# A hybrid encoder on one core: the second token tile of the mixing stage is turned by VectorE and scratch memory

## The chip, the cores and the metric

The kernel runs on one core of a Trainium2 chip. The time is device microseconds (us) of one execution. Before the change the median of three runs is 874.73 us (874.49 to 876.22).

## What is computed

The input x has 256 tokens of 1024 channels. Each of two layers does this, all in float32:

```
x = x + 0.5 * swiglu_1(rmsnorm(x))
p = rmsnorm(x) @ W_in                      # 1792 columns: U 512, V 512, Q 512, K 128, V' 128
a = gelu(u) * (W_s @ rmsnorm(gelu(v)) + b) # gating over 128 positions, 4 groups
o = attention(rmsnorm(q), rmsnorm(k), v')  # 8 q heads, 2 kv heads of 64, window 128, bias, sink
x = x + concat(a, o) @ W_out
x = x + 0.5 * swiglu_2(rmsnorm(x))
```

The tokens form two tiles of 128, called t = 0 and t = 1. A float32 product is made of three matmuls of rounded parts (hi by hi, hi by lo, lo by hi), so ScalarE (ACT) rounds each weight unit to `w_hi` and VectorE (DVE) makes the rest, `w_lo`. The word split below means this pair of steps.

## The kernel before, in words

Every engine has a program written out by hand, and the engines meet at semaphores only; no scheduler moves anything. Weights come in units of 1 MB (128 partitions x 2048), each as two DMAs that SP issues, into five raw buffers; a raw buffer is loaded anew when the `w_lo` of the unit that lay in it is made. SP's DMAs go out in program order, all on one queue (q1 in the profile); GpSimd (POOL) issues its own on another (q0).

A matmul needs x with channels on partitions, so after each update of x (`residual`) the two tiles must be turned. There are two ways in the kernel. By PE: `transpose_x` (L1791) turns a tile by eight 128 x 128 transposes into PSUM, DVE multiplies the gain in (`take_xg`, L1361), ACT rounds (`take_xT`, L904), DVE makes the rest (`take_xT_lo`, L1367). By a trip: DVE turns 32 x 32 blocks inside `residual` (L1339, one half of the channels at a time, counted by `x_turned`), SP stores each half to scratch memory `x_rows` (L585), waits for it, and loads it back in four DMAs per half with the blocks in their places (L590); then DVE multiplies the gain in (L1349), ACT rounds (L898), DVE makes the rest (L1353). Before the change the trip serves tile 1 ahead of three of the four SwiGLU stages; the mixing stage turns both tiles on PE.

The mixing stage on PE, before the change: KV of tile 0, `transpose_x` of tile 1, Q0 of tile 0, KV of tile 1, Q1 of tile 0, fill k0, Q0 of tile 1, fill k1, Q1 of tile 1, fill q0, V0 of tile 0, scores 0, V1 of tile 0, and so on. Q0 and Q1 are the two halves of the contraction for q (channels 0 to 511 and 512 to 1023), V0, V1, U0, U1 likewise; KV has both. A fill (L2027) is PE's turning of the normed k or q of a tile; scores r (L2039 to L2041) are four heads of one tile. After scores 0 the softmax runs in four rounds: `biased` on DVE (L1579), `exps` on ACT, `normalise` on DVE (L1611), `probs_T` on PE (L2057), `weighted` on PE (L2071), with splits of weight units between them on DVE.

The relative bias of attention is loaded by POOL from scratch memory in eight DMAs (L770, `xc<-bias_rows`), each released when PE has used a given weight unit, since the bias lies in a buffer of the SwiGLU stage.

Of the kernel before, what the change touches and what calls it, by code (L numbers as in the profile page):

```python
# [18 lines left out]
ACT = mybir.ActivationFunctionType  # L19
# [203 lines left out]

FILLS = ["k0", "k1", "q0", "q1", "p0a", "p0b", "p1a", "p1b", "p2a", "p2b", "p3a", "p3b"]
ROW_HALVES = (slice(0, 64), slice(64, 128))
# [3 lines left out]
TAKEN = ["KV0", "KV1", "Q0", "Q1", "V0", "V1", "U0", "U1"]  # L229
NORMED = ["K0", "K1", "Q0", "Q1", "V0", "V1"]  # L230


def encoder(nc, x, ffn1_norm, ffn1_w_in, ffn1_w_out, mix_norm, w_mix_in, sgu_norm, sgu_w, sgu_b,
# [26 lines left out]
    with ExitStack() as ctx:  # L260
# [181 lines left out]
        def n_xT_psum(L, q, t, half):  # L442

            before = {(0, 0): 0, (0, 1): 4, (0, 2): 8, (0, 3): 10, (1, 1): 12, (1, 2): 16}
            return before[L, q] + 2 * t + half + 1

        def n_trip(L, f):

            return 2 * L + f - 1

# [19 lines left out]
        def _(sp):  # L470
# [122 lines left out]
            def ffn_weights(s, after):  # L593
# [107 lines left out]
        def _(pool):  # L701
# [53 lines left out]
            for L in range(DEPTH):  # L755
# [19 lines left out]
                for t in range(2):  # L775
                    norm(L, f"Q{t}", 4 + 8 * t, NH, HD)
# [10 lines left out]
        def _(act):  # L787
# [323 lines left out]
            for L in range(DEPTH):  # L1111
# [13 lines left out]
                take(L, "Q0", qs[:, 0, :], ACT.Copy, MIX_A)  # L1125
                take_squares(L, "Q0", MIX_A)
                evacuate(L, "k0", kT_hi[:, :, 0:P], 2 * P, gcur[:, G_K:G_K + 1])
                evacuate(L, "k1", kT_hi[:, :, P:2 * P], 2 * P, gcur[:, G_K:G_K + 1])
                evacuate(L, "q0", qT_hi[:, 0, :, :], 512, gcur[:, G_Q:G_Q + 1])
                take(L, "Q1", qs[:, 1, :], ACT.Copy, MIX_A)  # L1130
# [33 lines left out]
        def _(dve):  # L1164
# [139 lines left out]
            def residual(L, ph, t):  # L1304
# [13 lines left out]
                for half in range(2):  # L1318
# [12 lines left out]
                    if t == 1 and half == 1 and ph != 1:  # L1331
# [4 lines left out]
                                             op0=ALU.mult, op1=ALU.add).then_inc(x_new, 1)  # L1336
                    if t == 1 and (ph == 1 or (ph == 2 and L < DEPTH - 1)):
                        dve.wait_ge(x_new, n_x_new(L, ph, 1, half))
                        dve.transpose(x_turns[:, half, :].rearrange("p (g k n) -> p g k n", g=4, k=4),  # L1339
                                      xh.rearrange("p (k g n) -> p g k n", g=4, k=4)).then_inc(x_turned, 1)  # L1340

            def take_xT_back(L, q):

                g0 = {0: 2 * KT, 2: KT}[q]
                for half in range(2):
                    dve.wait_ge(x_back[half], 64 * (n_trip(L, q // 2) + 1))
                    blocks = xgs[1][:, half, :].rearrange("p (i k n) -> p i k n", i=4, k=4)
# [310 lines left out]
            for L in range(DEPTH):  # L1658
# [4 lines left out]

                take_xT(L, 1, 1)
                sum_of(L, "K0", 0, 2, HD)
                scale_k(L, 0)
                split((2 * L, "mix", "V0"))
                sum_of(L, "K1", 2, 2, HD)
                scale_k(L, 1)
                sum_of(L, "Q0", 4, NH, HD)  # L1670
                evacuate_lo(L, "k0", kT_lo[:, 0, :, :], kT_hi[:, :, 0:P], gcur[:, G_K:G_K + 1])
                scale_q(L, 0)
                evacuate_lo(L, "k1", kT_lo[:, 1, :, :], kT_hi[:, :, P:2 * P], gcur[:, G_K:G_K + 1])
                split((2 * L, "mix", "V1"))
                evacuate_lo(L, "q0", qT_lo[:, 0, :, :], qT_hi[:, 0, :, :], gcur[:, G_Q:G_Q + 1])
                sum_of(L, "Q1", 12, NH, HD)
# [44 lines left out]
        def _(pe):  # L1721
# [392 lines left out]
            for L in range(DEPTH):  # L2114
# [10 lines left out]
                project((2 * L, "mix", "Q1"), 0, 1, C0[:, :], MIX_A).then_inc(proj_ready, 1)  # L2125
                pe.wait_ge(k_normed, L * 2 + 1)
                fill(L, "k0", [kd[:, 0, g, :] for g in range(2)])
                project((2 * L, "mix", "Q0"), 1, 0, C1[:, :], MIX_A)
                pe.wait_ge(k_normed, L * 2 + 2)
                fill(L, "k1", [kd[:, 1, g, :] for g in range(2)])  # L2130
                project((2 * L, "mix", "Q1"), 1, 1, C1[:, :], MIX_A)
                pe.wait_ge(q_normed, L * 2 + 1)
                fill(L, "q0", tiles(qs, 0))
                pe.wait_ge(sq_done, n_of(L, NORMED, "K0"))
                project((2 * L, "mix", "V0"), 0, 0, U[0][:, :], MIX_A)
                pe.wait_ge(tr_dve, n_of(L, BY_DVE, "q0"))
# [68 lines left out]
```

## Time and profile before

| what | value |
|---|---|
| median of 3 runs | 874.73 us (874.49 to 876.22) |
| the profiled execution | 874.02 us, span 872.2 us |
| PE busy | 867.2 us, 99% of the span |
| DVE, ACT busy | 709.3 us (81%), 506.7 us (58%) |
| share of the chain that ended last | PE 90%, DVE 7%, ACT 1%, DMA 1% |
| DMA | 194.51 MB, mean 223 GB/s |
| granted TensorE clock, mean | 1.000 |

The profiled execution lies 1.8 us outside its span. Starts and durations are in us; a matmul's end is modelled, so what a matmul costs on a busy PE is read from one start to the next. The mixing stage of the first layer runs from about 187 to 268 us, that of the second about 430 us later.

### The profile page before, as it was taken

The page shows a single profiled execution, that of the slowest core. Times are in us where ns is not written, and L with a number is a line of the kernel's source. Part 1 is how long each engine was busy: PE and PEld are TensorE (multiplying, and loading weights), DVE is VectorE, ACT ScalarE, POOL GpSimd, SP SyncE. Part 2 cuts the span into 40 slices and gives each one's busy share as a digit, 9 for nine tenths or more (in the row PEclk, how much of TensorE's full clock was granted, in tenths as well). Part 3 has the DMA queues.
Part 4 walks back from the last instruction along what each step waited for, and adds up shares of the span by engine and source line. Part 5 has one row for each costly group of instructions (what it writes and reads, how often), then busy time and mean ns, then how long its engine had stood idle before and what let it go on. Part 6 is the DMA issues. An engine that isn't in the chain of part 4 may idle for free.

```text
span 872.2 us, 11077 instructions
## 1 busy us (share of the span) xinstructions
PE 867.2 (99%) x4118; PEld 712.5 (82%) x4118; DVE 709.3 (81%) x857; ACT 506.7 (58%) x554; POOL 65.1 (7%) x123
## 2 busy tenths in 40 slices
PE   9999999999999999999999999999999999999998
PEld 7888888887788888888888888888877888888887
DVE  6798969677978898978687999786789788998773
ACT  6657556367847566457365564564678563764650
POOL 4301000032101000000010000000310010000000
DMA  9759677794096767766857687678912869667651
GB/s 315 265 193 301 205 255 262 245 243 169 30 300 201 266 201 257 253 212 226 273 188 238 198 302 258 196 255 290 244 51 90 260 207 312 217 230 243 232 188 49
DMA packets 138469, 194.51 MB, mean 223 GB/s; under 512 B 9796, under 2 KB 94600, under 8 KB 138416
## 3 DMA queue, kind: packets, MB, share of 16 engines
q1 hardware_dynamic: 136432, 189.17, 65.6%
q0 software_dynamic: 1808, 4.49, 2.7%
q8 instruction: 33, 0.54, 0.3%
q14 instruction: 20, 0.16, 0.1%
q10 hardware_dynamic: 176, 0.14, 0.0%
HBM read 179.61 MB, written 14.16 MB: 222 GB/s over the span
## 4 chain that ended last, share of the span: by engine, by line
PE 90%; DVE 7%; ACT 1%; DMA 1%; issue 1%; SPq 0%; ACTq 0%; DVEq 0%
PE U L1728 10%; PE U L1731 10%; PE U L1729 10%; PE TR L1728 8%; PE TR L1731 8%; PE TR L1729 8%; PE C L1759 5%; PE C L1760 5%; PE C L1765 5%; PE D L1765 5%; PE D L1759 5%; PE D L1760 5%; DVE w_lo L1175 2%; DVE sc L1579 2%; PE TR L1791 1%; PE U L1798 1%
## 5 line engine op out<-in xcount | busy, mean ns | idle before, releaser
L1175 DVE TENSOR_TENSOR w_lo<-raw,w_hi 128x2048 fp32r<-128x2048 f32 (+1 forms) x182 | 402.1, 2237 | 48.6 <-ACT w_hi L792 48.0
L792 ACT ACTIVATE w_hi<-raw 128x2048 fp32r<-128x2048 f32 (+1 forms) x178 | 330.9, 1892 | 152.3 <-DVE raw L1200 57.8
L1728 PE MATMUL U<-w_hi,xT 128*128 128x512 f32 (+1 forms) x384 | 147.7, 385 | 0.1
L1729 PE MATMUL U<-w_lo,xT 128*128 128x512 f32 (+1 forms) x384 | 146.2, 381 | 0.0
L1731 PE MATMUL U<-w_hi,xT 128*128 128x512 f32 (+1 forms) x384 | 146.1, 381 | 0.0
L1728 PE MATMUL TR<-w_hi,xT 128*128 128x512 f32 x224 | 87.4, 390 | 0.0
L1731 PE MATMUL TR<-w_hi,xT 128*128 128x512 f32 x224 | 87.2, 389 | 0.0
L1729 PE MATMUL TR<-w_lo,xT 128*128 128x512 f32 x224 | 87.1, 389 | 0.0
L1728 PEld LDWEIGHTS U<-w_hi,xT 128*128 128x128 f32 x384 | 72.2, 188 | 15.6 <-issue 0.9
L1731 PEld LDWEIGHTS U<-w_hi,xT 128*128 128x128 f32 x384 | 72.2, 188 | 13.9
L1729 PEld LDWEIGHTS U<-w_lo,xT 128*128 128x128 f32 x384 | 72.2, 188 | 13.5
L1200 DVE TENSOR_TENSOR raw<-raw 128x2048 f32<-128x2048 f32 x32 | 72.5, 2287 | 7.2 <-DMA raw<-in_ffn_w_in_dram 7.2
L1759 PE MATMUL C<-w_hi,hT_hi 128*128 128x512 f32 x176 | 68.9, 391 | 0.0
L1760 PE MATMUL C<-w_lo,hT_hi 128*128 128x512 f32 x176 | 68.5, 389 | 0.0
L1759 PE MATMUL D<-w_hi,hT_hi 128*128 128x512 f32 x160 | 62.6, 392 | 0.0
L1760 PE MATMUL D<-w_lo,hT_hi 128*128 128x512 f32 x160 | 62.3, 389 | 0.0
L1731 PEld LDWEIGHTS TR<-w_hi,xT 128*128 128x128 f32 x224 | 42.1, 188 | 8.8
L1729 PEld LDWEIGHTS TR<-w_lo,xT 128*128 128x128 f32 x224 | 42.1, 188 | 8.7
L1728 PEld LDWEIGHTS TR<-w_hi,xT 128*128 128x128 f32 x224 | 42.0, 188 | 8.7
L1765 PE MATMUL C<-w_hi,hT_lo 128*128 128x512 f32 x176 | 47.1, 389 | 0.0
L1765 PE MATMUL D<-w_hi,hT_lo 128*128 128x512 f32 x160 | 42.8, 389 | 0.0
L1759 PEld LDWEIGHTS C<-w_hi,hT_hi 128*128 128x128 f32 x176 | 33.0, 188 | 6.9
(228 smaller groups left out, 1249.7 us busy)
## 6 DMA issues: line engine op xcount, KB each, us to landing
raw<-in_ffn_w_in_dram SPq DMA_DIRECT2D x168, 512.0 KB, 5.2
raw<-in_ffn_w_out_dram SPq DMA_DIRECT2D x88, 512.0 KB, 5.6
raw<-in_w_mix_in_dram SPq DMA_DIRECT2D x28, 512.0 KB, 9.0
raw<-in_w_mix_out_dram SPq DMA_DIRECT2D x16, 512.0 KB, 5.1
h_rows<-qs SPq DMA_DIRECT2D x31, 256.0 KB, 3.0
gv<-h_rows SPq DMA_DIRECT2D x124, 64.0 KB, 2.1
raw<-in_ffn_w_in_dram SPq DMA_DIRECT2D x16, 256.0 KB, 5.0
xc<-bias_rows POOLq DMA_DIRECT2D x16, 192.0 KB, 8.9
```

Of the source, the lines that this page charges most:

```text
L792: return act.activation(w_hi[:, slot_of(u), cols], raw[:, raw_of(u), cols], ACT.Copy)
L1175: return dve.tensor_tensor(w_lo[:, slot_of(u), cols], raw[:, raw_of(u), cols], w_hi[:, slot_of(u), cols].bitcast(F32), ALU.subtract)
L1200: dve.tensor_tensor(a, a, b, ALU.add).then_inc(terms_added, 1)
L1579: ins = dve.tensor_tensor_reduce(sc[:, r % 2, i, :], acc[0][i % 2][:, (i // 2) * S:(i // 2 + 1) * S], bias[:, hh, (1 - t) * P:(1 - t) * P ...
L1728: pe.matmul(out_, x_hi, w_hi[:, slot, c], start=start, stop=False, skip_group_check=reopened)
L1729: pe.matmul(out_, x_hi, w_lo[:, slot, c], start=False, stop=False, skip_group_check=reopened)
L1731: last = pe.matmul(out_, x_lo, w_hi[:, slot, c], start=False, stop=stop, skip_group_check=reopened)
L1759: pe.matmul(acc[t][n][:, :], lhs_hi(kk), w_hi[:, slot, cols], start=start and kk == 0, stop=False)
L1760: pe.matmul(acc[t][n][:, :], lhs_hi(kk), w_lo[:, slot, cols], start=False, stop=False)
L1765: last = pe.matmul(acc[t][n][:, :], lhs_lo(kk), w_hi[:, slot, kk * D + n * 512:kk * D + (n + 1) * 512], start=False, stop=stop and kk == 1)
L1791: last = pe.transpose(TR[half][:, i * P:(i + 1) * P], xs[:, t, k * P:(k + 1) * P], ident[:, :])
L1798: return pe.matmul(U[t][:, :], xT_hi[:, k, t * P:(t + 1) * P], w_of[:, k // 4, kk * 512:(kk + 1) * 512], start=k == 0 and w_of is w_hi, st ...
```

## The change

Tile 1 of the mixing stage goes by the trip: `residual` turns its blocks for the stage after SwiGLU 1 too, `transpose_x(L, 1, 1)` is gone from PE, and SP makes the trip after the loads of Q, V and U and ahead of those of `W_out`. PE's, ACT's and DVE's programs for the stage's opening are written in another order, and seven of POOL's eight bias loads are released by earlier units: three by in 10 where it was out 7, four by out 7 where it was out 8.

```diff
 (the trip's numbering; n_trip before: 2 * L + f - 1)
+            return 3 * L + q - 1
...
 (SP, after the loads of KV, Q, V, U)
+                trip_of_x(n_trip(L, 1))
                 for i in range(3):
                     load_mix_out(L, i)
...
 (POOL)
-                for i, u in enumerate([(s, "sum", 7, "B22"), *[(s, "out", 7)] * 3, *[(s, "out", 8)] * 4]):
+                for i, u in enumerate([(s, "sum", 7, "B22"), *[(s, "in", 10, 1)] * 3, *[(s, "out", 7)] * 4]):
...
 (ACT)
-                take_xT(L, 1, 1)
                 take(L, "KV0", kv[:, 0, :], ACT.Copy, 4 * HD)
+                split((2 * L, "mix", "V0"))
                 take_squares(L, "K0", 2 * HD)
-                split((2 * L, "mix", "V0"))
+                take_xT_back(L, 1)
+                take(L, "Q0", qs[:, 0, :], ACT.Copy, MIX_A)
+                take_squares(L, "Q0", MIX_A)
                 split((2 * L, "mix", "V1"))
                 take(L, "KV1", kv[:, 1, :], ACT.Copy, 4 * HD)
                 take_squares(L, "K1", 2 * HD)
+                evacuate(L, "k0", kT_hi[:, :, 0:P], 2 * P, gcur[:, G_K:G_K + 1])
                 split((2 * L, "mix", "U0"))
...
+                evacuate(L, "q0", qT_hi[:, 0, :, :], 512, gcur[:, G_Q:G_Q + 1])
                 evacuate(L, "k1", kT_hi[:, :, P:2 * P], 2 * P, gcur[:, G_K:G_K + 1])
...
 (DVE, residual)
-                    if t == 1 and (ph == 1 or (ph == 2 and L < DEPTH - 1)):
+                    if t == 1 and (ph < 2 or L < DEPTH - 1):
...
 (DVE, the stage)
-                take_xT(L, 1, 1)
+                split((2 * L, "mix", "V0"))
                 sum_of(L, "K0", 0, 2, HD)
+                take_xT_back(L, 1)
                 scale_k(L, 0)
...
+                scale_q(L, 1)
                 biased(L, 0)
-                scale_q(L, 1)
                 split((2 * L, "mix", "U0"))
...
 (PE)
-                pe.wait_ge(xg_done, n_tran(L, 1, 0, 1))
-                transpose_x(L, 1, 1)
                 project((2 * L, "mix", "Q0"), 0, 0, C0[:, :], MIX_A)
+                project((2 * L, "mix", "Q1"), 0, 1, C0[:, :], MIX_A).then_inc(proj_ready, 1)
+                pe.wait_ge(sq_done, n_of(L, NORMED, "K0"))
+                project((2 * L, "mix", "V0"), 0, 0, U[0][:, :], MIX_A)
                 pe.wait_ge(xT_lo_done, n_tran(L, 1, 1, 1))
                 project((2 * L, "mix", "KV"), 1, 0, U[1][:, 0:4 * HD], 4 * HD)
...
+                project((2 * L, "mix", "V1"), 0, 1, U[0][:, :], MIX_A).then_inc(proj_ready, 1)
+                pe.wait_ge(tr_dve, n_of(L, BY_DVE, "k1"))
                 pe.wait_ge(sq_done, n_of(L, NORMED, "Q1"))
                 scores(L, 0)
-                project((2 * L, "mix", "V1"), 0, 1, U[0][:, :], MIX_A).then_inc(proj_ready, 1)
```

So PE now does: KV of tile 0, Q0, Q1 and V0 of tile 0, KV of tile 1, fill k0, Q0 of tile 1, fill q0, Q1 of tile 1, fill k1, V1 of tile 0, scores 0, V0 of tile 1, fill q1, V1 of tile 1, scores 1. The rows of the program show the moves where the prediction speaks of them.

On PE, behind KV of tile 0 (U is PSUM, `xT` the turned x), a piece of the difference:

```order
 L1729 MATMUL U<-w_lo,xT 128x256
 L1731 MATMUL U<-w_hi,xT 128x256
-L1791 MATMUL TR<-ident,xs 128x128 x8
 L1728 MATMUL C<-w_hi,xT 128x512
 L1729 MATMUL C<-w_lo,xT 128x512
```

The eight transposes of tile 1 are gone, and Q0 of tile 0 follows KV at once.

On SP, between the loads of the mixing stage's weights, a piece of the difference:

```order
 L481 DMA raw<-in_w_mix_in_dram 128x4x256 x2
 L481 DMA raw<-in_w_mix_in_dram 128x2x512 x12
+L585 DMA x_rows<-sc 128x512 x2
+L590 DMA sc<-x_rows 32x4x128 x8
 L481 DMA raw<-in_w_mix_out_dram 128x1024 x6
```

The trip's two stores and eight loads stand behind all fourteen loads of `W_in` on the queue.

On DVE, from the turning of `ws` for the gating to the norming of q of tile 1 (`scale_q`, L1559), before:

```order
L1680 STREAM_TRANSPOSE wsT<-ws 128x512
L1579 ISA sc,mx<-C,xc,sinks 128x256
L1579 ISA mx 128x1
L1579 ISA sc,mx<-C,xc,sinks 128x256
L1579 ISA mx 128x1
L1579 ISA sc,mx<-C,xc,sinks 128x256
L1579 ISA mx 128x1
L1579 ISA sc,mx<-C,xc,sinks 128x256
L1579 ISA mx 128x1
L1585 TENSOR_SCALAR nmx<-mx 128x4
L1586 TENSOR_TENSOR sd<-sinks,mx 128x4
L1559 TENSOR_TENSOR qs<-qs,rstd 128x512
```

and the same place after the change, from the last rest of k (L1598) and the sums for q of tile 1 (L1544):

```order
L1598 SCALAR_TENSOR_TENSOR hT_hi<-TR,gcur,kT_hi 128x256
L1544 TENSOR_REDUCE sums<-sq 128x8
L1680 STREAM_TRANSPOSE wsT<-ws 128x512
L1559 TENSOR_TENSOR qs<-qs,rstd 128x512
L1579 ISA sc,mx<-C,xc,sinks 128x256
```

The norming of q of tile 1 stands ahead of the first round of the softmax, where it stood behind it.

## Rows read from the trace of the kernel before

**Rows 1.** The page, parts 1 and 5: busy us (share) of engines; DVE's rests of weights.

```profile
PE 867.2 (99%) x4118; PEld 712.5 (82%) x4118; DVE 709.3 (81%) x857; ACT 506.7 (58%) x554; POOL 65.1 (7%) x123
...
L1175 DVE TENSOR_TENSOR w_lo<-raw,w_hi 128x2048 fp32r<-128x2048 f32 (+1 forms) x182 | 402.1, 2237 | 48.6 <-ACT w_hi L792 48.0
```

**Rows 2.** Timeline of PE, first layer's mixing stage: start, duration, line, what.

```profile
190.01 1.04 PE L1791 MATMUL TR<-ident,xs 128*128 128x128 f32 x8
...
193.65 0.28 PE L1728 MATMUL U<-w_hi,xT 128*128 128x256 f32 x1
...
196.52 0.40 PE L1728 MATMUL C<-w_hi,xT 128*128 128x512 f32 x1
...
199.28 0.38 PE L2027 MATMUL TR<-ident,kd 128*128 128x128 f32 x2
...
202.25 0.38 PE L2027 MATMUL TR<-ident,kd 128*128 128x128 f32 x2
...
208.52 0.39 PE L2039 MATMUL C<-kT_hi,qT_hi 64*128 64x256 f32 x2
```

**Rows 3.** Softmax: timelines of DVE and PE's loads; a window of all engines.

```profile
209.70 0.48 DVE L1579 CUSTOM_DVE_ANT_0 sc<-C,xc,sinks 128x256 f32<-128x256 f32 x1 [0.63 <-issue]
...
230.62 0.57 PEld L2057 LDWEIGHTS TR<-ident,sc 64*128 64x128 f32 x16 [0.51 <-DVE sc L1611]
...
209.70:230.60 20.90, 20.87 (x148) 15.36 (x147) 20.38 (x70) 18.45 (x45) 2.08 (x3) 1.00 0.07 26
```

**Rows 4.** Timelines of DVE, SP: the residual here, one trip at the second layer's start.

```profile
186.75 1.45 DVE L1335 SCALAR_TENSOR_TENSOR xs<-D,inv,xs 128x512 f32<-128x512 f32 x2
...
441.39 0.71 DVE L1339 STREAM_TRANSPOSE sc<-xs 128x512 f32<-128x512 f32 x1
...
444.15 3.66 SPq L590 DMA_DIRECT2D sc<-x_rows  x8
...
449.44 0.69 DVE L1349 TENSOR_TENSOR sc<-sc,gcur 128x512 f32<-128x512 f32 x1 [0.98 <-DMA sc<-x_rows]
450.05 1.48 DVE L1353 TENSOR_TENSOR xT<-sc,xT 128x512 fp32r<-128x512 f32 x2
```

**Rows 5.** DMA queues from 165.5 to 197.8 us: packets, MB, engines' share.

```profile
q1 hardware_dynamic: 4395, 7.32, 78.0%
q0 software_dynamic: 448, 1.38, 25.1%
```

**Rows 6.** The same from 179.4 to 185.4 us.

```profile
q1 hardware_dynamic: 232, 0.45, 53.0%
```

**Rows 7.** DMAs issued from 181 to 183 us: count, KB each, us to landing.

```profile
raw<-in_w_mix_in_dram SPq DMA_DIRECT2D x2, 512.0 KB, 16.6
```

**Rows 8.** Stores of 256 KB: issued at 109.49 us, and at 266.09 us.

```profile
h_rows<-qs SPq DMA_DIRECT2D x1, 256.0 KB, 6.3
...
x_rows<-sc SPq DMA_DIRECT2D x1, 256.0 KB, 2.0
```

**Rows 9.** Timeline of SP ahead of the first of these two stores.

```profile
106.68 2.00 SPq L481 DMA_DIRECT2D raw<-in_ffn_w_in_dram  x4
```

**Rows 10.** Timelines of ACT, DVE, POOL: norming of q, tile 1.

```profile
202.67 0.48 ACT L1079 ACTIVATE kT_hi<-TR,gcur 128x256 fp32r<-128x256 f32 x1 [1.56 <-PE TR L2027]
...
206.47 0.68 ACT L1056 ACTIVATE qs<-C,inv 128x512 f32<-128x512 f32 x1
...
207.76 0.69 DVE L1544 TENSOR_REDUCE sums<-sq 128x8 f32<-128x512 f32 x1 [0.19 <-ACT sq L1065]
...
208.93 1.64 POOL L721 TENSOR_TENSOR rstd<-mean,mhalf 128x8 f32<-128x8 f32 x1
...
211.59 0.68 DVE L1559 TENSOR_TENSOR qs<-qs,rstd 128x512 f32<-128x512 f32 x1
```

**Rows 11.** Timeline of PE's weight loads: eight transposes at the start, eight in the stage.

```profile
4.91 1.72 PEld L1791 LDWEIGHTS TR<-ident,xs 128*128 128x128 f32 x8
...
189.91 0.90 PEld L1791 LDWEIGHTS TR<-ident,xs 128*128 128x128 f32 x8
```

More of the change, by code:

```diff
@@ L220, in runs_of_buckets @@
     return [(int(rel[a]), int(rel[z - 1]) + 1, int(b[a])) for a, z in zip(cuts, cuts[1:])]
-FILLS = ["k0", "k1", "q0", "q1", "p0a", "p0b", "p1a", "p1b", "p2a", "p2b", "p3a", "p3b"]
+FILLS = ["k0", "q0", "k1", "q1", "p0a", "p0b", "p1a", "p1b", "p2a", "p2b", "p3a", "p3b"]
 ROW_HALVES = (slice(0, 64), slice(64, 128))
@@ L229 @@
 TAKEN = ["KV0", "KV1", "Q0", "Q1", "V0", "V1", "U0", "U1"]
-NORMED = ["K0", "K1", "Q0", "Q1", "V0", "V1"]
+NORMED = ["K0", "Q0", "K1", "Q1", "V0", "V1"]
 def encoder(nc, x, ffn1_norm, ffn1_w_in, ffn1_w_out, mix_norm, w_mix_in, sgu_norm, sgu_w, sgu_b,
@@ L442, in n_xT_psum, with n_trip @@
         def n_xT_psum(L, q, t, half):
-            before = {(0, 0): 0, (0, 1): 4, (0, 2): 8, (0, 3): 10, (1, 1): 12, (1, 2): 16}
+            before = {(0, 0): 0, (0, 1): 4, (0, 2): 6, (0, 3): 8, (1, 1): 10, (1, 2): 12}
             return before[L, q] + 2 * t + half + 1
-        def n_trip(L, f):
-            return 2 * L + f - 1
+        def n_trip(L, q):
+            return 3 * L + q - 1
         def n_x_new(L, ph, t, half):
@@ L616, in ffn_weights @@
                     load_out(s, 0)
-                    trip_of_x(s - 1)
+                    trip_of_x(n_trip(s // 2, 2 * (s % 2)))
                     load_in(s, 2, 0)
@@ L774, in _ @@
                     norm(L, f"K{t}", 2 * t, 2, HD)
-                for t in range(2):
                     norm(L, f"Q{t}", 4 + 8 * t, NH, HD)
@@ L1123, in _ @@
                 take_squares(L, "K1", 2 * HD)
+                evacuate(L, "k0", kT_hi[:, :, 0:P], 2 * P, gcur[:, G_K:G_K + 1])
                 split((2 * L, "mix", "U0"))
-                take(L, "Q0", qs[:, 0, :], ACT.Copy, MIX_A)
-                take_squares(L, "Q0", MIX_A)
-                evacuate(L, "k0", kT_hi[:, :, 0:P], 2 * P, gcur[:, G_K:G_K + 1])
+                evacuate(L, "q0", qT_hi[:, 0, :, :], 512, gcur[:, G_Q:G_Q + 1])
                 evacuate(L, "k1", kT_hi[:, :, P:2 * P], 2 * P, gcur[:, G_K:G_K + 1])
-                evacuate(L, "q0", qT_hi[:, 0, :, :], 512, gcur[:, G_Q:G_Q + 1])
                 take(L, "Q1", qs[:, 1, :], ACT.Copy, MIX_A)
@@ L1342, in take_xT_back @@
             def take_xT_back(L, q):
-                g0 = {0: 2 * KT, 2: KT}[q]
+                g0 = {0: 2 * KT, 1: 0, 2: KT}[q]
                 for half in range(2):
-                    dve.wait_ge(x_back[half], 64 * (n_trip(L, q // 2) + 1))
+                    dve.wait_ge(x_back[half], 64 * (n_trip(L, q) + 1))
                     blocks = xgs[1][:, half, :].rearrange("p (i k n) -> p i k n", i=4, k=4)
@@ L1662, in _ @@
                 ffn(L, 0, [(2 * L, "mix", n) for n in ("KV", "Q0", "Q1")])
-                take_xT(L, 1, 1)
+                split((2 * L, "mix", "V0"))
                 sum_of(L, "K0", 0, 2, HD)
+                take_xT_back(L, 1)
                 scale_k(L, 0)
-                split((2 * L, "mix", "V0"))
+                sum_of(L, "Q0", 4, NH, HD)
+                split((2 * L, "mix", "V1"))
+                scale_q(L, 0)
                 sum_of(L, "K1", 2, 2, HD)
+                evacuate_lo(L, "k0", kT_lo[:, 0, :, :], kT_hi[:, :, 0:P], gcur[:, G_K:G_K + 1])
                 scale_k(L, 1)
-                sum_of(L, "Q0", 4, NH, HD)
-                evacuate_lo(L, "k0", kT_lo[:, 0, :, :], kT_hi[:, :, 0:P], gcur[:, G_K:G_K + 1])
-                scale_q(L, 0)
+                evacuate_lo(L, "q0", qT_lo[:, 0, :, :], qT_hi[:, 0, :, :], gcur[:, G_Q:G_Q + 1])
                 evacuate_lo(L, "k1", kT_lo[:, 1, :, :], kT_hi[:, :, P:2 * P], gcur[:, G_K:G_K + 1])
-                split((2 * L, "mix", "V1"))
-                evacuate_lo(L, "q0", qT_lo[:, 0, :, :], qT_hi[:, 0, :, :], gcur[:, G_Q:G_Q + 1])
                 sum_of(L, "Q1", 12, NH, HD)
@@ L2119, in _ @@
                 pe.wait_ge(x_new, n_x_new(L, 0, 1, 1))
-                pe.wait_ge(xg_done, n_tran(L, 1, 0, 1))
-                transpose_x(L, 1, 1)
                 project((2 * L, "mix", "Q0"), 0, 0, C0[:, :], MIX_A)
+                project((2 * L, "mix", "Q1"), 0, 1, C0[:, :], MIX_A).then_inc(proj_ready, 1)
+                pe.wait_ge(sq_done, n_of(L, NORMED, "K0"))
+                project((2 * L, "mix", "V0"), 0, 0, U[0][:, :], MIX_A)
                 pe.wait_ge(xT_lo_done, n_tran(L, 1, 1, 1))
                 project((2 * L, "mix", "KV"), 1, 0, U[1][:, 0:4 * HD], 4 * HD)
-                project((2 * L, "mix", "Q1"), 0, 1, C0[:, :], MIX_A).then_inc(proj_ready, 1)
                 pe.wait_ge(k_normed, L * 2 + 1)
@@ L2128, in _ @@
                 project((2 * L, "mix", "Q0"), 1, 0, C1[:, :], MIX_A)
+                pe.wait_ge(q_normed, L * 2 + 1)
+                fill(L, "q0", tiles(qs, 0))
+                project((2 * L, "mix", "Q1"), 1, 1, C1[:, :], MIX_A)
                 pe.wait_ge(k_normed, L * 2 + 2)
                 fill(L, "k1", [kd[:, 1, g, :] for g in range(2)])
[L2131 to L2136, printed above, removed]
+                project((2 * L, "mix", "V1"), 0, 1, U[0][:, :], MIX_A).then_inc(proj_ready, 1)
+                pe.wait_ge(tr_dve, n_of(L, BY_DVE, "k1"))
                 pe.wait_ge(sq_done, n_of(L, NORMED, "Q1"))
                 scores(L, 0)
-                project((2 * L, "mix", "V1"), 0, 1, U[0][:, :], MIX_A).then_inc(proj_ready, 1)
+                project((2 * L, "mix", "V0"), 1, 0, U[1][:, :], MIX_A)
                 pe.wait_ge(q_normed, L * 2 + 2)
                 fill(L, "q1", tiles(qs, 1))
-                project((2 * L, "mix", "V0"), 1, 0, U[1][:, :], MIX_A)
+                project((2 * L, "mix", "V1"), 1, 1, U[1][:, :], MIX_A)
                 pe.wait_ge(tr_dve, n_of(L, BY_DVE, "q1"))
                 scores(L, 1)
-                project((2 * L, "mix", "V1"), 1, 1, U[1][:, :], MIX_A)
                 probs_T(L, 0)
```

## The prediction

> **What bounds the kernel now.** I read the page first, then PE's timeline through the mixing stage, then the chain of work that ended last, then the DMA queues. PE is busy 99% of the span [rows 1], so a stage is worth what PE does in it, plus what PE waits. In the opening of the mixing stage PE has no gap: from the transposes of tile 1 at 190.01 us to scores 0 at 208.52 its instructions follow one another [rows 2]. Behind scores 0 the chain of work that ended last leaves PE and runs on DVE: the softmax starts there at 209.70, DVE is busy 20.38 of the next 20.90 us, and PE's turning of the third round's probabilities, at 230.62, is released by DVE's division and not by PE's own work before it [rows 3]. So two things set the end of this stage: how much PE has to do up to scores 0, and a chain of 20.9 us on DVE that starts when scores 0 are there. The reader should keep the second in mind, since the page, with PE at 99%, hides it.
>
> **What is removed.** The eight transposes: from their start to the next KV matmul is 3.64 us, and in it lies one projection of 12 matmuls, which takes 2.76 us where nothing stands ahead of it (196.52 to 199.28) [rows 2]. So the transposes cost 0.88 us a layer, 1.8 us in all. That is the whole gain, 0.2% of the time, which is also about what a measurement of this kernel can tell from no change. DVE's multiplication from PSUM, ACT's rounding and DVE's rest stay, with the same shapes, from scratch memory's copy.
>
> **What the trip costs where the queue is empty.** DVE's two transposes of 0.71 us stand between and behind the two residual halves of 0.73 us [rows 4], so the first half is turned at 186.75 + 0.73 + 0.71 = 188.2 us. From the turned half (441.39 + 0.71 = 442.1) to the multiplication of the second half, 449.44, a trip takes 7.3 us on an idle queue [rows 4]; then the multiplication and two rests, 449.44 to 451.53, take 2.1. So tile 1 would be ready at 188.2 + 7.3 + 2.1 = 197.6. PE, with KV of tile 0 done at 190.01, now does Q0, Q1 and V0 of tile 0, 3 x 2.76, and asks for tile 1 at 198.3. With an empty queue the trip is hidden, with 0.7 us to spare. The three projections find their units in time: the rest of Q1 moves behind DVE's second transpose, to 188.2 + 0.73 + 0.71 + 2.2 = 191.8, for 192.8, and V0's, 2.2 us long too, to 194.0 at the earliest, for 195.5 [rows 1, 2, 4].
>
> **What it costs here.** The queue isn't empty. Up to 197.8 us q1 carries 7.32 MB, which is the fourteen loads of W_in, and q0 carries 1.38 MB of bias [rows 5]. The last of the fourteen, U1's, are issued at 182 to 183 and land 16.6 us later [rows 7]. The trip's stores stand behind them in SP's program. That a store waits for what is ahead in its queue is shown by two stores of 256 KB: one on an idle queue lands after 2.0 us, one issued at 109.49 behind four loads of 512 KB, the first issued at 106.68, lands after 6.3 [rows 8, 9]. The moved bias loads don't help: while bias moves, q1 gets 0.45 MB in 6 us, a third of its mean of 7.32 MB in 32.3 us [rows 5, 6], so the two queues divide the engines, and their shares of the engines' time, 78.0 and 25.1%, leave none over. Whichever goes first, the sum of their work is the same, and U1's last byte comes at about 197.8, now as before. The bias, moved up, only leaves more of W_in to be moved when the store is issued at 188.2.
>
> Here the Trainium skill (page "DMA: Bandwidth & Descriptors", section "Issuing engines are not separate DMA queues") speaks against the change: DMAs of all issuing engines end on the same 16 DMA engines and interleave, so that another issuer saves issue time only. By it, too, moving the bias up frees nothing for the trip, and the time is the forecast's; if POOL's loads had engines of their own, it would be that of the first rival below. The trace agrees with the page: 0.45 MB in 6 us beside the bias.
>
> So U1, issued at about 182.4, lands at 199.0 [rows 7]. The first store lands one store's moving later: by the pair of rows 8 and 9, 2.36 MB from 106.68 to 115.8, 0.26 MB take 1.0 us at most, and I take 0.8: 199.8. From the first of the loads back to the multiplication of the second half is 5.3 us (444.15 to 449.44 [rows 4]), at 205.1; rests done at 207.2. PE asked at 198.3: a wait of **8.9 us**. I take **8.6** a layer, since the layers won't be alike to a few tenths. Its bounds: 0, if the store were not held, and 11, if the returning loads also met new traffic, which I see none of, since the loads of W_out stand behind the trip. ACT and DVE can't use the time: both stand in their order at the halves of tile 1, with Q0's taking, V1's split and all that follows behind them.
>
> **What the new order costs.** With T0 the moment at which tile 1 is ready: KV of tile 1 takes 2.87 us (193.65 to 196.52), then fill and projection, twice, 6.27 (202.25 to 208.52), so Q1 of tile 1 ends at T0 + 9.1 [rows 2]. ACT then first evacuates fill k1, which is new behind Q1 (0.4 us to its start, as from 202.25 to 202.67, and 0.5), and takes q of tile 1 at T0 + 10.0. From there the chain of the norm is as before: the sums on DVE 1.3 us later (206.47 to 207.76), POOL's power 1.2 later, 1.64 long, then DVE's norming of q, 0.6 until the next [rows 10]: T0 + 14.8. Before the change this norming stood behind the first round of the softmax; now the round waits for it. Scores 0 themselves are done at T0 + 9.1 + 3.0 (fill k1, V1) + 1.2 = T0 + 13.3, so the norming, not PE, is what comes last. With T0 at 198.3 the softmax starts at 213.1 against 209.70 [rows 3, 10]: **3.4 us later**, and this has the 0.88 us of the transposes in it already. DVE's chain behind it doesn't get shorter: the norming of q that left it (0.6 us) only uncovers the wait for ACT's exponentials ahead of q1's rest. PE meanwhile has less to do between scores 0 and scores 1 (V1 of tile 0 is gone from there), but it waits for that chain at scores 2 and 3 and at the third round, as at 230.62.
>
> **TensorE's clock.** The granted clock reads 1.00 all through the stage [rows 3], the upper level of 1.2 and 2.4 GHz. At the start of the kernel, when PE had only begun, eight transposes took 1.72 us, against 0.90 in the stage [rows 11]: half the rate. A wait of 8.6 us is far above any that PE has in the stage now, so I expect the lower level behind it. If all of KV of tile 1 ran at half rate, it would cost 2.87 us more; at the least nothing. I take **2.0** a layer, nearer the upper end, since at the start the low rate was still there at 4.9 us.
>
> The Trainium skill ("TensorE: Matmul & The Clock Gate", Part 1) says that an idle array falls to 1.2 GHz and comes back after sustained work. No row before shows it in mid-kernel, so the fall stays an assumption from the start's rows; by the page the time is the forecast's.
>
> **The sum.** Against the profiled execution's own 874.02 us, which lies 0.7 below the median of 874.73: 2 x (3.4 + 8.6 + 2.0) = 28.0, so 902.0, and with the 0.7 **902.7 us** as a median, 3.2% slower.
>
> **The rivals.** *On time:* the store isn't held behind the loads, or they are through by 188. For it: the trip of rows 4 takes 7.3 us, and tile 1 would then be ready 0.7 us before PE asks; against it: the 16.6 us of U1's loads. Then only the new order stays, 2 x 3.4 = 6.8: 881.5. *No fall of the clock:* the wait is there, but PE comes back at full rate, as the granted clock's 1.00 everywhere would have it: 4.0 less, 898.7. The page on the clock speaks against this one. *Faster:* the trip is on time and the softmax chain takes the later start without handing it on. It needs 3.4 us of slack between the start of the softmax and 230.62; then PE's own work decides, and the transposes' 1.8 us come back: 873.0. Against it: DVE is idle 0.5 us in those 20.9, and PE's weight load waits 0.51 us on it there [rows 3]. It decides from the point where PE, not DVE, comes last at the third round. That the change doesn't do what it says is excluded: the program has no transposes left there.
>
> **How the numbers follow.** Late trip with the fall of the clock 0.52, late trip without it 0.20, on time with the later softmax 0.14, faster 0.08, and 0.06 for something between that cancels to within 0.2% (873.0 to 876.5). The late cases together reach from 893 (a wait of 5.5 us and no fall) to 908 (a wait of 10 and all of KV at half rate), and hold 0.72; to hold 8 in 10 the range must take in the on-time case, whose lower side, with a softmax start 2.3 us later, is about 879. So 879 to 908. Slower by over 0.2%: 0.86; within: 0.06; faster: 0.08.
>
> **What the profile after would show.** PE's longest idle time, 7 to 10 us, just ahead of KV of tile 1 in each layer, released by DVE's L1353; the two `x_rows` stores of this trip landing 10 us or more after their issue, the idle-queue ones still 2; the first L1579 about 14.8 us after tile 1's last rest, with L1559 right ahead of it; matmuls of 256 columns at 0.24 us instead of 0.12 behind the wait. If the stores land in 2 to 3 us, the late trip is wrong; if L1579 follows scores 0 at once, the norming's part of the 3.4 is; if the third round's `probs_T` no longer waits for DVE, the handed-on delay is.

## The result and the profile after

The changed kernel takes **904.09 us** (median of 5 runs, 903.13 to 904.95) against 874.74 us (5 runs): ratio 1.0336, 95% interval 1.0325 to 1.0348. It is 29.4 us slower, 14.7 a layer. The profiled execution has a span of 902.3 us, against 872.2 before.

The page of the changed kernel: part 1, the clock row of part 2, and part 4 (the chain that ended last).

```profile
PE 874.7 (97%) x4102; PEld 719.1 (80%) x4102; DVE 713.0 (79%) x861; ACT 507.6 (56%) x554; POOL 65.6 (7%) x123
...
PEclk9999999997999999999999999999898999999999
...
PE 84%; DVE 6%; DMA 5%; ACT 3%; issue 1%; SPq 1%; POOL 0%; ACTq 0%; DVEq 0%; POOLq 0%
```

PE was busy 99% [rows 1] and is busy 97%, DMA stands in the chain with 5% where it had 1%, and the clock row has a dip in each layer's mixing stage. The timeline of PE there, first layer (start, duration, line, what, idle time before):

```profile
197.92 0.39 PE L1731 MATMUL U<-w_hi,xT 128*128 128x512 f32 x1
207.13 0.58 PE L1728 MATMUL U<-w_hi,xT 128*128 128x256 f32 x1 [8.82 <-DVE xT L1353]
...
212.42 0.53 PE L2027 MATMUL TR<-ident,kd 128*128 128x128 f32 x2
...
221.83 0.39 PE L2039 MATMUL C<-kT_hi,qT_hi 64*128 64x256 f32 x2
```

The transposes that stood at 190.01 [rows 2] are gone. Instead PE is idle for 8.8 us before KV of tile 1, and KV itself takes 207.13 to 212.42 = 5.3 us where it took 2.87. The second layer's wait is 8.1 us, and KV takes 5.1 us there. SP's timeline of the same kernel shows what is late.

```profile
188.21 1.72 SPq L585 DMA_DIRECT2D x_rows<-sc  x2
199.79 3.65 SPq L590 DMA_DIRECT2D sc<-x_rows  x8
```

SP issues the first of the loads back as soon as the first store has landed, so 199.79 is that moment. DMAs issued from 181 to 183 us, and from 188 to 189.5 (count, KB, us to landing):

```profile
raw<-in_w_mix_in_dram SPq DMA_DIRECT2D x2, 512.0 KB, 16.0
```

```profile
x_rows<-sc SPq DMA_DIRECT2D x1, 256.0 KB, 11.6
```

The store lands 11.6 us after its issue, where one on an idle queue took 2.0 [rows 8], and just behind the last loads of W_in: of the two loads of W_in above, whose median is 16.0 us, the later is issued at 182.5 and lands after 16.6, at 199.1. DVE's timeline shows the tile arriving, and then the first round of the softmax:

```profile
203.18 0.69 DVE L1349 TENSOR_TENSOR sc<-sc,gcur 128x512 f32<-128x512 f32 x1 [8.21 <-DMA sc<-x_rows]
...
205.60 1.48 DVE L1353 TENSOR_TENSOR xT<-sc,xT 128x512 fp32r<-128x512 f32 x2
...
223.74 0.69 DVE L1559 TENSOR_TENSOR qs<-qs,rstd 128x512 f32<-128x512 f32 x1 [1.60 <-POOL rstd L722]
224.35 0.48 DVE L1579 CUSTOM_DVE_ANT_0 sc<-C,xc,sinks 128x256 f32<-128x256 f32 x1
```

The softmax starts at 224.35, 14.65 us later than the 209.70 of [rows 3]: the loss of this layer is complete at this point. Right ahead of it stands the norming of q of tile 1 (L1559), and that waits for POOL. The windows of the stage (busy us of PE, PEld, DVE, ACT, POOL, then the granted clock, DMA share, GB/s):

```profile
188.00:198.00 10.00, 10.00 (x54) 8.54 (x52) 6.19 (x6) 3.69 (x5) 3.04 (x4) 1.00 1.03 337
198.00:207.00 9.00, 0.31 (x2) 0.00 (x0) 2.60 (x5) 1.91 (x4) 0.00 (x0) 0.75 0.54 158
207.00:210.00 3.00, 2.87 (x13) 2.87 (x14) 1.82 (x5) 2.30 (x2) 1.50 (x2) 0.50 1.01 412
210.00:213.00 3.00, 3.00 (x16) 2.98 (x15) 2.23 (x2) 0.34 (x1) 0.36 (x1) 0.55 0.28 76
213.00:216.00 3.00, 3.00 (x17) 2.48 (x16) 1.25 (x4) 2.56 (x4) 0.89 (x2) 1.00 0.88 328
```

The clock is at 1.00 until the wait, is at the lower level (0.50, 1.2 GHz) behind it for all of KV, and is back after 213. It falls once more in the softmax rounds, where it stayed at 1.00 before [rows 3]. PE now waits for DVE there, three times between 229 and 234, for 0.9, 0.5 and 1.2 us. The windows of the first layer, and one of the second:

```profile
231.00:234.00 3.00, 1.43 (x22) 1.29 (x24) 2.96 (x13) 2.76 (x6) 0.00 (x0) 0.87 0.00 0
234.00:237.00 3.00, 3.00 (x16) 2.40 (x14) 2.93 (x7) 2.98 (x9) 0.00 (x0) 0.56 0.00 0
...
679.00:682.00 3.00, 3.00 (x9) 2.41 (x8) 2.93 (x9) 2.97 (x6) 0.00 (x0) 0.50 0.02 5
```

What this second fall costs is read on DVE, from the start of the softmax to the first residual of the stage's end (L1335). Before the change, first layer, and after it, first and second layer:

```profile
258.29 1.29 DVE L1335 SCALAR_TENSOR_TENSOR xs<-C,xs 128x512 f32<-128x512 f32 x2 [2.54 <-PE C L1765]
```

```profile
272.71 1.29 DVE L1335 SCALAR_TENSOR_TENSOR xs<-C,xs 128x512 f32<-128x512 f32 x2 [1.16 <-PE C L1765]
...
668.49 0.47 DVE L1579 CUSTOM_DVE_ANT_0 sc<-C,xc,sinks 128x256 f32<-128x256 f32 x1
...
718.19 1.29 DVE L1335 SCALAR_TENSOR_TENSOR xs<-C,xs 128x512 f32<-128x512 f32 x2 [2.92 <-PE C L1765]
```

It was 48.6 us (209.70 to 258.29) and is 48.4 in the first layer, where the clock is back by 237, but 49.7 in the second, where it is back only after 682.

### The profile page after: what moved, and what is told of

The parts are those of the page before. It is cut to its first block, busy times and chain, and to the rows that moved or that the text cites. A ratio compares the mean times of both kernels' runs of the same rounds, so it can differ in the third digit from the quotient of the medians.

```text
span 902.3 us, 11071 instructions
## 1 busy us (share of the span) xinstructions
PE 874.7 (97%) x4102; PEld 719.1 (80%) x4102; DVE 713.0 (79%) x861; ACT 507.6 (56%) x554; POOL 65.6 (7%) x123
## 4 chain that ended last, share of the span: by engine, by line
PE 84%; DVE 6%; DMA 5%; ACT 3%; issue 1%; SPq 1%; POOL 0%; ACTq 0%; DVEq 0%; POOLq 0%
PE U L1728 9%; PE U L1731 9%; PE U L1729 9%; PE TR L1728 8%; PE TR L1731 8%; PE TR L1729 8%; PE C L1759 5%; PE C L1760 5%; PE C L1765 5%; PE D L1765 4%; PE D L1759 4%; PE D L1760 4%; DMA x_rows<-sc 3%; DVE w_lo L1175 2%; SPq L590 1%
## 5 line engine op out<-in xcount | busy, mean ns | idle before, releaser
L1728 PE MATMUL U<-w_hi,xT 128*128 128x512 f32 (+1 forms) x384 | 149.8, 390 | 17.4 <-DVE xT L1353 17.4
L1731 PE MATMUL U<-w_hi,xT 128*128 128x512 f32 (+1 forms) x384 | 148.1, 386 | 0.0
L1729 PE MATMUL U<-w_lo,xT 128*128 128x512 f32 (+1 forms) x384 | 148.1, 386 | 0.0
L1728 PEld LDWEIGHTS U<-w_hi,xT 128*128 128x128 f32 x384 | 74.3, 194 | 33.3 <-DVE xT L1353 18.7
L1731 PEld LDWEIGHTS U<-w_hi,xT 128*128 128x128 f32 x384 | 74.3, 193 | 13.9
L1729 PEld LDWEIGHTS U<-w_lo,xT 128*128 128x128 f32 x384 | 74.4, 194 | 13.5
```

Source lines behind the costliest of these rows:

```text
L1728: pe.matmul(out_, x_hi, w_hi[:, slot, c], start=start, stop=False, skip_group_check=reopened)
L1729: pe.matmul(out_, x_hi, w_lo[:, slot, c], start=False, stop=False, skip_group_check=reopened)
L1731: last = pe.matmul(out_, x_lo, w_hi[:, slot, c], start=False, stop=stop, skip_group_check=reopened)
```

## The experiments

Each kernel is the changed one with the edit shown, unless it says otherwise. Its time is set against runs of the kernel before on the same chip, whose medians were 874.0 to 874.9 us.

**The trip first.** Is it the two U loads that hold the stores?

```diff
                 for name, col in (("Q", 2 * MIX_A), ("V", MIX_A), ("U", 0)):
+                    if name == "U":
+                        trip_of_x(n_trip(L, 1))
                     for u in range(2):
                         load_mix(L, f"{name}{u}", col, MIX_A, 4 * u)
-                trip_of_x(n_trip(L, 1))
```

> The changed kernel, with the trip of token tile 1 placed on SP's queue ahead of the two U loads instead of behind them. Held-queue theory (the stores land late because SP's queue still moves the U loads): at the time of the stores (188.2 us) the queue has about 1.1 MB left of the Q and V loads, the first store lands at about 192 to 193 instead of 199.8, TensorE's wait for the turned tile falls from 9 us to 0.5 to 2.5 us per layer, its clock stays at full speed or falls for less long, and only the order's 3.3 us per layer remain: 881 to 888 us. Rival (the trip itself is slow, through its small pieces or through the bias loads on the other queue, wherever it stands): the wait stays at 6 us per layer or more, 898 to 904 us.

892.4 us (890.2 to 894.8), ratio 1.0201 (1.0184 to 1.0218): 12 us won, but less than was expected. SP's timeline and PE's wait, then windows:

```profile
188.72 1.72 SPq L585 DMA_DIRECT2D x_rows<-sc  x2
195.37 3.65 SPq L590 DMA_DIRECT2D sc<-x_rows  x8
```

```profile
202.71 0.58 PE L1729 MATMUL U<-w_hi,xT 128*128 128x256 f32 x1 [3.90 <-DVE xT L1354]
```

```profile
201.00:204.00 3.00, 1.29 (x6) 1.29 (x7) 2.64 (x6) 2.70 (x4) 0.00 (x0) 0.58 1.00 378
204.00:207.00 3.00, 3.00 (x16) 3.00 (x16) 2.08 (x1) 0.89 (x1) 1.85 (x2) 0.50 1.06 401
207.00:210.00 3.00, 3.00 (x16) 2.69 (x16) 1.58 (x4) 1.76 (x4) 0.43 (x2) 0.78 1.03 410
```

The first store lands in 6.6 us instead of 11.6, and the wait goes from 8.8 to 3.9 us (3.1 in the second layer). So the U loads do hold the trip. But it landed at 195.4, not 192 to 193, and behind the 3.9 us the clock reads 0.50. The expectation had counted the bytes left on the queue and missed how slowly they move, which the next run shows.

**The trip first, the bias loads late.** As above, with the bias loads at their old place:

```diff
-                for i, u in enumerate([(s, "sum", 7, "B22"), *[(s, "in", 10, 1)] * 3, *[(s, "out", 7)] * 4]):
+                for i, u in enumerate([(s, "sum", 7, "B22"), *[(s, "out", 7)] * 3, *[(s, "out", 8)] * 4]):
```

> As the run with the trip ahead of the U loads, but with the bias loads at the kernel before's place (behind the last output weights of the feed-forward stage). It prices the moved bias loads once SP's queue is clear. Theory (two queues share the same DMA engines): the second batch of bias loads, then issued at about 188 us, runs beside the trip, and the wait grows by 1 to 4 us per layer against the run with the trip first: 884 to 896 us. Rival (the bias loads' place does nothing for the trip): the time of the run with the trip first, within 1 us.

886.7 us (885.7 to 889.5), ratio 1.0149 (1.0131 to 1.0168). The time lies inside the expected numbers, but the sign is opposite to the theory behind them: this is 5.7 us **faster** than the run before it, not slower. Timelines of SP and PE, and the same window of the clock:

```profile
188.22 1.72 SPq L585 DMA_DIRECT2D x_rows<-sc  x2
193.40 3.64 SPq L590 DMA_DIRECT2D sc<-x_rows  x8
```

```profile
200.73 0.38 PE L1729 MATMUL U<-w_hi,xT 128*128 128x256 f32 x1 [2.42 <-DVE xT L1354]
```

```profile
201.00:204.00 3.00, 3.00 (x27) 3.00 (x27) 1.81 (x3) 2.01 (x3) 1.85 (x2) 1.00 1.01 386
```

The queues from 165.5 to 188 us (packets, MB, share of 16 engines), first with the bias early, then with it late:

```profile
q1 hardware_dynamic: 2911, 4.27, 71.0%
q0 software_dynamic: 388, 1.21, 32.0%
```

```profile
q1 hardware_dynamic: 3264, 5.26, 72.0%
q0 software_dynamic: 343, 1.09, 29.9%
```

With the bias late, q1 has moved 1 MB more by the time the stores are issued: the ten loads ahead of the trip have 5.24 MB, so all of them are through. The bias itself has moved only 0.12 MB less, and the shares are nearly the same, so the bytes of the bias are not the reason. The reason is how slowly W_in moves while bias moves. The queues from 174 to 177 us, bias early, then late:

```profile
q0 software_dynamic: 100, 0.35, 65.4%
q1 hardware_dynamic: 105, 0.21, 44.0%
```

```profile
q1 hardware_dynamic: 601, 1.17, 105.7%
```

Together the two queues move 0.56 MB in these 3 us, and q1 alone moves 1.17. Late bias moves in part when q1 has nothing left to move (186 to 189 us, in the last section). The store then has only bias beside it. It lands 1.5 us sooner, the wait is 2.4 us (1.3 in the second layer), and the clock stays at 1.00 behind it; it falls only later, in the softmax rounds. The two spans of 893.0 and 883.9 us are 9.1 apart. The waits of both layers, 7.0 and 3.7, make 3.3 of it, and KV of tile 1, which takes 5.3 us in each layer there and 3.0 here, makes 4.7.

**The bias loads late, nothing else.** The second diff alone.

> The changed kernel with the bias loads alone put back to the kernel before's place. Theory of the forecast (the moved bias loads don't help, since both queues share the engines and the sum of what must move ahead of the stores is the same): 903 to 907 us, the wait 9 to 10 us per layer. Rival (the earlier bias loads are what keeps the trip from being later still): the wait grows by 2 us per layer or more, 908 us or more.

902.8 us (901.4 to 904.1), ratio 1.0328 (1.0312 to 1.0343), not to be told from the changed kernel's 1.0336, and just under the theory's 903 to 907; wait 8.6 and 8.4 us. The stores, issued from 188 to 195 us:

```profile
x_rows<-sc SPq DMA_DIRECT2D x2, 256.0 KB, 11.0
```

So where the U loads stand ahead of the trip, the place of the bias is worth nothing that these runs could show.

**The order alone.** The new order everywhere, but tile 1 turned by PE, no trip. The core of the diff:

```diff
-                trip_of_x(n_trip(L, 1))
...
-                take_xT_back(L, 1)
+                take_xT(L, 1, 1)
...
                 pe.wait_ge(x_new, n_x_new(L, 0, 1, 1))
+                pe.wait_ge(xg_done, n_tran(L, 1, 0, 1))
+                transpose_x(L, 1, 1)
                 project((2 * L, "mix", "Q0"), 0, 0, C0[:, :], MIX_A)
```

> The kernel before with the new order of attention's opening units and the moved bias loads, but with token tile 1 turned by TensorE as before: no trip. Theory (the order itself delays the first softmax round by 3.4 us per layer in the forecast, 4.2 without the gain of the removed transposes, and VectorE's chain hands that on): 882 to 884 us. Rival (the shift of the first softmax round is made good in the rounds behind it, and the whole loss is the wait): 874 to 877 us.

882.8 us (882.3 to 883.1), ratio 1.0099 (1.0084 to 1.0114), as the theory had it. DVE's timeline:

```profile
213.14 0.69 DVE L1558 TENSOR_TENSOR qs<-qs,rstd 128x512 f32<-128x512 f32 x1 [1.60 <-POOL rstd L721]
213.75 0.47 DVE L1578 CUSTOM_DVE_ANT_0 sc<-C,xc,sinks 128x256 f32<-128x256 f32 x1
```

With no wait and the clock at 1.00 up to there, the softmax starts 4.05 us later than in [rows 3], and the time is 8.8 us longer.

**Two parts of the order.** First the kernel before with V1 of tile 0 moved alone:

```diff
-                scores(L, 0)
                 project((2 * L, "mix", "V1"), 0, 1, U[0][:, :], MIX_A).then_inc(proj_ready, 1)
+                scores(L, 0)
```

> The kernel before with one pair of lines swapped on TensorE: the second half of V of token tile 0 stands ahead of the first scores instead of behind them, as the changed kernel has it. Theory (the first softmax round starts by these 2.7 us later and VectorE's chain hands it on): 2 to 2.7 us per layer, 878.5 to 880 us. Rival (TensorE has the same work, and the slack ahead of the later scores and products takes it up): within 1 us of 874.5.

880.6 us (880.0 to 881.7), ratio 1.0068 (1.0049 to 1.0086). DVE's timeline:

```profile
212.40 0.48 DVE L1579 CUSTOM_DVE_ANT_0 sc<-C,xc,sinks 128x256 f32<-128x256 f32 x1 [3.36 <-issue]
```

The softmax starts 2.70 us later, one half projection of PE, and the time is 2.9 us a layer longer, a little over the expected 2 to 2.7: nothing is made good behind it. Then the run of the order alone with the norming put back behind the round:

```diff
-                scale_q(L, 1)
                 biased(L, 0)
+                scale_q(L, 1)
```

> The run with the new order alone (882.8 us, no trip), with the norming of Q tile 1 put back behind the biasing of the first softmax round. Theory (of the order's loss of 4.1 us per layer, the second half of V of tile 0 makes 2.7, and the norming the rest): 879.5 to 880.8 us, as with that half of V alone. Rival (the norming of Q tile 1 comes in time in the new order, once the tile isn't late): 882 to 883 us.

880.3 us (879.3 to 880.4), ratio 1.0059 (1.0042 to 1.0076); the softmax starts at 212.17 us, 1.6 earlier than with the norming ahead. So of the 4.05 us the norming makes 1.6, and the half projection nearly all the rest.

The same edit in the changed kernel:

> The changed kernel with one line moved: the norming of Q tile 1 stands behind the biasing of the first softmax round on VectorE, as in the kernel before. It prices that part of the order. Theory (the first softmax round waits for the norming's own 0.7 us and for the inverse root ahead of it, and VectorE's chain hands that on): 1 to 1.6 us per layer earlier, 900.8 to 902 us. Rival (the softmax is then held by the scores, which come no sooner, or the chain makes it good): within 0.7 us of 904.

901.7 us (900.5 to 903.5), ratio 1.0315 (1.0292 to 1.0337): the expected gain, but its interval overlaps the changed kernel's, so the time alone would not show it. Its trace does: from the start of KV of tile 1 to the softmax it takes 14.95 us (207.96 to 222.91) against 17.22, and of these 2.3 us the clock makes 0.8 (KV in 4.5 us instead of 5.3), so that 1.5 are left for the norming.

**The clock.** Matmuls of the identity, used by nothing, fill PE's wait:

```diff
                 project((2 * L, "mix", "V0"), 0, 0, U[0][:, :], MIX_A)
+                warm_up(70, ident[:, :])
                 pe.wait_ge(xT_lo_done, n_tran(L, 1, 1, 1))
```

> The changed kernel with 70 added 128x128 matmuls of the identity (some 0.11 us each, about 8 us) on TensorE behind the V matmuls of token tile 0, in the wait for the turned tile 1; their result is used by nothing. The wait stays as long, but TensorE is busy in most of it. Clock theory: the granted clock stays at 1.00 behind the wait, KV of tile 1 takes 2.9 us instead of 5.3, and the kernel ends 2.0 to 2.6 us earlier per layer: 899 to 900.5 us. Rival (the slow matmuls behind the wait are hidden by other engines' work, as the first softmax round has other inputs): within 1 us of the changed kernel's 904.

912.3 us (910.6 to 913.5), ratio 1.0428 (1.0407 to 1.0448): a miss in size. PE's timeline shows why:

```profile
198.03 15.80 PE L2096 MATMUL C<-ident 128*128 128x128 f32 x140
```

The trace has 140 matmuls for the 70 that are written. Each takes 0.11 us, as was expected, but each written one costs two, 0.22 us. They ran until 213.58, 6.5 us past the moment at which KV could have started. KV started there with the clock at 1.00, and the softmax at 228.30: only 3.95 us later than in the changed kernel, not 6.45. So 2.5 us came back. With 38 in place of 70 they end in time:

> As the run that kept TensorE busy, with 38 of the added matmuls in place of 70. There one took 0.22 us, so 70 of them ran 6.5 us past the turned tile; 38 take 8.4 us and end before it. Clock theory: the granted clock stays at 1.00 through and behind the wait, KV of tile 1 starts with the tile at about 207 us and takes 2.9 us, the first softmax round starts 2.4 us earlier than in the changed kernel, and the kernel takes 898.5 to 900 us. Rival (slow matmuls behind the wait are hidden by other engines' work): 903 to 905 us.

900.2 us (897.9 to 901.0), ratio 1.0285 (1.0270 to 1.0301). Timelines of PE and DVE, and the windows:

```profile
207.19 0.39 PE L1728 MATMUL U<-w_hi,xT 128*128 128x256 f32 x1 [0.44 <-DVE xT L1353]
```

```profile
221.94 0.48 DVE L1579 CUSTOM_DVE_ANT_0 sc<-C,xc,sinks 128x256 f32<-128x256 f32 x1
```

```profile
198.00:207.00 9.00, 8.75 (x78) 8.52 (x76) 2.54 (x4) 1.85 (x4) 0.00 (x0) 1.00 0.53 158
207.00:210.00 3.00, 2.81 (x23) 2.81 (x24) 1.82 (x5) 2.37 (x2) 1.44 (x2) 1.00 0.98 385
```

The tile comes at the same moment (207.19 against 207.13), PE does useless work until 206.75, and the softmax starts 2.4 us earlier. The clock's second fall, in the softmax rounds, is there in this run too. The time is just above the expected 898.5 to 900, 3.9 us below the changed kernel's.

**Can the change be saved?** The second run with V1 of tile 0 (and its split on ACT and DVE) moved into PE's wait, and the norming behind:

```diff
                 take_squares(L, "K0", 2 * HD)
+                split((2 * L, "mix", "V1"))
                 take_xT_back(L, 1)
...
                 project((2 * L, "mix", "V0"), 0, 0, U[0][:, :], MIX_A)
+                project((2 * L, "mix", "V1"), 0, 1, U[0][:, :], MIX_A).then_inc(proj_ready, 1)
                 pe.wait_ge(xT_lo_done, n_tran(L, 1, 1, 1))
```

> The run with the trip ahead of the U loads and the bias loads at their old place (886.7 us), with two further edits: the second half of V of token tile 0 (its split on ScalarE and VectorE too) moved into TensorE's wait for the turned tile, and the norming of Q tile 1 behind the first softmax round. Theory (what is left of the loss is the remaining wait of 1 to 2.4 us per layer and the late first softmax round; both edits take work out from between the turned tile and that round): the wait goes to under 0.5 us, the first softmax round starts 3 to 3.5 us earlier, at about 212 us against 209.7 in the kernel before: 878 to 881 us, still over the kernel before, since the tile itself is ready 7 us later than with TensorE's transposes. Rival (the late readiness of the tile is handed on whatever stands around it): 884 us or more.

881.4 us (880.9 to 882.6), ratio 1.0077 (1.0059 to 1.0095). That is just above the theory's 878 to 881. No wait for tile 1 is left, and the granted clock reads 1.00 from 186 to 260 us, the softmax rounds with it. But PE now waits in another place, and DVE starts its softmax 3.5 us later than before the change:

```profile
212.02 0.39 PE L2040 MATMUL C<-kT_hi,qT_hi 64*128 64x256 f32 x2 [1.81 <-ACT sq L1066]
```

```profile
213.19 0.48 DVE L1580 CUSTOM_DVE_ANT_0 sc<-C,xc,sinks 128x256 f32<-128x256 f32 x1
```

It is the best of the kernels with the trip, and still slower than the kernel before. A trip on another engine's queue was not tried.

All runs in one table, first layer of the profiled execution; "a layer" is half of the median less the kernel before's:

```
                          wait for    first softmax   later than    time lost
                          tile 1 us   round at us     209.70 us     a layer us
changed kernel               8.8        224.35          14.65         14.7
trip first                   3.9        219.96          10.26          9.2
trip first, bias late        2.4        215.47           5.77          6.4
bias late                    8.6        223.23          13.53         14.4
order alone                  0          213.75           4.05          4.4
order, norming behind        0          212.17           2.47          2.8
V1 ahead, in before          0          212.40           2.70          2.9
norming behind               9.4        222.91          13.21         13.4
PE busy, 70                  0          228.30          18.60         18.7
PE busy, 38                  0.4        221.94          12.24         12.7
V1 in the wait               0          213.19           3.49          3.2
```

The last two columns agree within 1.1 us in all eleven kernels. The largest gap is that of the kernel with the trip first, whose profiled execution is the longest of its four (894.77 us, 10.4 a layer).

## Why the prediction was right

It gave 902.7 us; 904.09 was measured, and the forecast case is the one that came.

**Where the loss is counted.** It said that the end of the stage hangs on the start of DVE's softmax chain, though PE is busy 99%. The table shows this, and so does the stretch from the softmax's start to the first residual. It is 48.6 us in both layers before the change. In the eleven kernels, two layers each, it is 48.3 to 48.7 in 18 of the 22 layers and 49.5 to 50.0 in the other four. So what delays the start is handed on one for one, and in four layers some 0.9 to 1.4 us come on top. In all four the clock falls in the softmax rounds; but it does so in other layers too that lose nothing, and no run tests it there, so that this part is the clock's is not shown. The "faster" rival needed 3.4 us of slack there; V1 moved alone in the kernel before shows none.

**The held stores.** The landing was predicted at 199.8 and measured at 199.79, tile 1 at 207.2 and at 207.1, and a wait of 8.6 a layer was 8.8 and 8.1. That the loads ahead of the stores cause it is shown by the first two runs. The "on time" rival was right only about what would then remain: it gave 881.5, and the order without a late tile measures 882.8 with PE's transposes still in it.

**The moved bias.** "Whichever goes first, the sum of their work is the same" gave the right time for the fourteenth load: late bias alone changes nothing. It does not hold for the tenth. Once the trip stands behind ten loads only, the early bias has slowed them, and putting it back is worth 5.7 us. The shares of the engines' time are also no measure of work that is used up: [rows 5] add to over 100%, and q1's share is 71 to 72% for 4.27 MB and for 5.26. The Trainium skill ("DMA: Bandwidth & Descriptors", "Issuing engines are not separate DMA queues") has DMAs of all issuers interleave on the same engines, and the trace agrees with it: from 174 to 177 us q1 moves 0.21 MB beside bias and 1.17 without.

**The order.** Predicted 3.4 us a layer with the transposes' gain in it. PE now asks for tile 1 at 198.3; before the change it started KV of tile 1 at 193.65, which is 4.65 us sooner. From KV to the softmax it was 16.05 us and is 14.75 with the clock kept (207.19 to 221.94 in the run with 38 matmuls). So 4.65 - 1.30 = 3.35. The norming was rightly named as what comes last: 1.6 us. The 0.88 us of the transposes can be read in the run of the order alone: from their start to KV of tile 1 takes 9.06 us there (190.06 to 199.12), and in the changed kernel the same three projections take 8.19 (189.96 to 197.92, the last matmul's start, and its 0.23), which leaves 0.87.

**The clock.** The mechanism was right, and the size a little short: 2.0 a layer was taken, and KV of tile 1 took 5.3 and 5.1 us against 2.87, so 2.4 and 2.2. The 38 matmuls give back 2.4 us in the first softmax's start and 3.9 in the time, 2.0 a layer. Nearly all of KV ran at the lower level. The fall was a better guess than its evidence: the transposes at the start of the kernel before took twice as long, but the granted clock reads 1.00 there (4 to 8 us), so those rows do not show the lower level. The Trainium skill's account ("TensorE: Matmul & The Clock Gate", Part 1), an idle array that falls and comes back with sustained work, was an assumption in the prediction; behind the waits of 8.8 and 8.1 us the runs agree with it. The second fall, in the softmax rounds, the prediction did not have.

**The sum.** In the first layer, 8.8 + 2.4 + 3.35 = 14.6, against a softmax 14.65 us later; in the second, 8.1 + 2.2 + 3.35 = 13.65, against 13.6 (from the stage's first residual, 627.19 to 668.49, where it was 611.90 to 639.60). Both together are 28.3, and the forecast's terms were 28.0. The two spans are 30.1 us apart. Of the other 1.8, 1.1 come on top in the second layer's softmax rounds, and 0.9 in the SwiGLU stages between the two mixing stages, in which the other kernels too differ from the kernel before, by -0.3 to +1.1. These two the forecast did not have. With the 0.3 of the terms they make 2.1, and less the 0.7 that the prediction had added for the median this is its miss of 1.4 us. That the terms' own misses nearly cancel (the waits 0.3 shorter than taken over both layers, the clock 0.6 longer) is luck.

## What to carry to other kernels

A transfer's time from issue to use is set by what its queue still has to move, and by what other queues move beside it; read when the last load ahead of it lands, and not what the transfer takes on an idle queue. An engine at 99% can hide that another engine's chain sets the end: find the instruction at which that chain starts, and price every move by how much later it starts. Work taken off the busiest engine buys only its own time (0.9 us here), so what takes its place has to be there before the engine asks.

## What the runs showed of the hardware

- Behind waits of 3.9 and 3.1 us (trip first) the granted clock read 0.50, behind 2.4 and 1.3 us (bias late too) it stayed at 1.00. So a wait that is cut only in part can leave its second price standing. One long wait isn't needed either: in the changed kernel the clock fell to 0.50 at about 233 us, after PE had stood idle 0.9, 0.5 and 1.2 us within 4.3 us.
- From the landing of the first store to PE's first matmul on the tile took 7.34 us in the changed kernel (199.79 to 207.13), 7.34 with the trip first and 7.33 with the bias late too, with the issue of eight loads, 3.65 us, in it.
- Bias is dear for its bytes. With the trip first and the bias late, only bias moves from 186 to 189 us:

```profile
q0 software_dynamic: 146, 0.45, 107.4%
```

  That is 0.45 MB in 3 us with the engines full, where W_in alone moved 1.17 MB from 174 to 177 us. Beside each other they moved 0.35 and 0.21.
- A written 128x128 matmul of the identity in float32 stands in the trace as two of 0.11 us each (140 for 70), where a transpose of that shape is one of 0.11 (0.90 for eight [rows 11]).
